# Half-length spectra, keys exchanged by transfers, and looser waits around the cross attention, in a two-block network kernel

### Which function is being tuned?

```python
def memory_cross_attention(hn, mem_n, w_q, w_kv, w_o):
    q = (hn @ w_q).reshape(b, s, H_X, HEAD_DIM)
    kv = (mem_n @ w_kv).reshape(b, m, 2, H_X, HEAD_DIM)
    ...
    return o @ w_o

def long_conv(u, filt):
    length = u.shape[1]
    uf = jnp.fft.rfft(u.astype(jnp.float32), n=2 * length, axis=1)
    kf = jnp.fft.rfft(filt, n=2 * length, axis=0)
    return jnp.fft.irfft(uf * kf[None], n=2 * length, axis=1)[:, :length]

def apply_axial_rope(x, cos, sin):
    xr1, xr2, xc1, xc2 = jnp.split(x.astype(jnp.float32), 4, axis=-1)
    out = jnp.concatenate([xr1 * cr - xr2 * sr, xr1 * sr + xr2 * cr,
                           xc1 * cc - xc2 * sc, xc1 * sc + xc2 * cc], axis=-1)

def retention_mixer(h_lat, h_ctx, w_in, w_out, logit_f, logit_b, rope_cos, rope_sin, ctx_out):
    # q, k, v, g = split(h @ w_in); q and k of x are rotated by apply_axial_rope, those of the context are not
    ...
```

### What was edited?

- The positions of the signal and of the filter taps are dealt into even and odd ones, and only half of the frequencies are transformed: one product for the even and one for the odd positions, each into a bank of its own. ScalarE copies the even part out, and VectorE makes the two halves of the frequencies as sum and difference of both parts. A fourth bank joins the three.
- For the keys of the retention the exchange of partition halves is two transfers that ScalarE begins, of the copy that it has made, in place of the product; the bank is free with that copy. The sign moves into the sine table.
- Around the cross attention two fences go: TensorE waits for the last query copy, and the output projection for each part of the attention's output. That projection takes its weights as blocks of 2 by 1024; more weights are prepared beside the norm.
- Smaller shifts of place: the filter network's layers and sines are placed apart, the context's norm starts later, a crossing norm applies one more tile earlier, branch work of the first block is dealt out faster, and a part of the retention's output projection is held back behind the next head.

```diff
@@ -52,7 +52,7 @@
     for m in range(128):
         b, d = m // 64 * 64, m % 64
         rot32[b + (d + 32) % 64, m] = -1.0 if d < 32 else 1.0
-        rot64[(m + 64) % 128, m] = -1.0 if m < 64 else 1.0
+        rot64[(m + 64) % 128, m] = 1.0
...
         ang = (q[:, None] * inv[None, :]).astype(f32).astype(np.float64)
-        parts += [np.cos(ang).T[pick], np.sin(ang).T[pick]]
+        parts += [np.cos(ang).T[pick], np.sin(ang).T[pick] * np.where(np.arange(128) < 64, -1.0, 1.0)[:, None]]
...
-    w = 2.0 * math.pi * (np.arange(NT) + 0.5) / 512.0
+    w = 2.0 * math.pi * (np.concatenate([np.arange(128), 255 - np.arange(128)]) + 0.5) / 512.0
     ph = np.arange(NT)[:, None] * w[None, :]
+
+    def halves(a):
+        return a[:, 0:128].reshape(128, 256)
+
     out["dft"] = np.concatenate(
-        [tiled(np.cos(ph)), tiled(np.sin(ph)), tiled(np.cos(ph.T) / 256), tiled(np.sin(ph.T) / 256)], axis=1).astype(f32)
+        [halves(np.cos(ph)), halves(np.sin(ph)), tiled(np.cos(ph.T) / 256), tiled(np.sin(ph.T) / 256)], axis=1).astype(f32)
...
-    out["win"] = tiled(np.exp((-tl * np.abs(deltas)).astype(f32).astype(np.float64))).astype(f32)
+    out["win"] = np.exp((-tl * np.abs(deltas)).astype(f32).astype(np.float64)).reshape(128, 1024).astype(f32)
...
-HYENA = (3, 4, 5)
+HYENA = (3, 4, 5, 7)
...
+def halved(nk, n):
+    return nk if nk < 3 and nk * n <= 1024 else (nk + 1) // 2
...
@@ -442,13 +450,14 @@
         self.prepare(AHEAD)
         for m in range(n // P):
             yield
-            self.catch_up()
+            if T > NT:
+                self.catch_up()
             evacuate(m, (name, m))
...
@@ -524,8 +533,7 @@
                 self.norm_sums(Ns[0])
             elif v == ("second set", 1):
                 self.norm_spread(Ns[0]["name"], [Ns[0]])
-                next(lat)
-                next(lat)
+                self.some(lat, 3)
             elif v == ("second set", 2):
...
+        values = self.project_n(("vx", l), self.io["w_kv_x"][l], 256, 256, mp, 2, lambda nb, m, f: self.keep(f, self.A[:, kv + 512 + m * NT:kv + 768 + m * NT], m % 2), group=(0, 7), ahead=1)
         qx, hi, lo = 4096, 5120, 5632
         run(self.project_t(("qx", l), self.io["w_q_x"][l], 0, 256, h, lambda m, f: self.keep(f, self.A[:, qx + m * NT:qx + (m + 1) * NT], 1, 0.125)))
-        self.fence()
+        self.await_queries(l)
         ox = self.pair(("ox", l), hi, lo, 2, NT)
-        ox.parts = lambda c: []
         rings = self.pair_rings(("x", l), PAIR_C, 3, 2, 256)
+        ox.parts = lambda c: [rings[2].freed(2 * c + 1)]
         units = []
         for r in range(2):
             for t in range(2):
...
         self.pipeline(units, values, 5, put_off=False)
-        self.fence()
+        self.prepare_beside()
         nf = self.norm(("ffn", l), NORM1, NT)
-        run(self.project_t(("o_x", l), self.io["w_o_x"][l], 0, 1024, ox, self.add_x(1.0, nf), group=WIDE, hurry=True))
+        run(self.project_t(("o_x", l), self.io["w_o_x"][l], 0, 1024, ox, self.add_x(1.0, nf), group=WIDE, wide=1024, hurry="rounded"))
         h = self.H1(("h ffn", l))
-        self.next_norm(nf, self.xl, h, gain=self.cl("norm_ffn", 8 * l, 8))
+        self.prepare_beside(True)
+        self.norm_sums(nf)
+        self.norm_spread(nf["name"], [nf])
+        h.norm = nf["name"]
+        self.norm_apply(nf, self.xl, h, gain=self.cl("norm_ffn", 8 * l, 8), then=lambda c: c == 3 and self.prepare_beside())
...
@@ -677,7 +689,7 @@
 
     def context_norm(self, pair):
         N = self.half_norm(1)
-        for c in range(6):
+        for c in range(13):
             yield
         self.await_context()
         for c in range(8):
@@ -812,7 +824,7 @@
         self.meet(rotated)
         beside = chain(ups("a", 0, gb, **few), gates("b", 0, gb, **few), ups("b", 0, gb, **few),
                        gates("a", 1, gb, **few), ups("a", 1, gb, **few), gates("b", 1, gb, **few), ups("b", 1, gb, **few))
-        self.pipeline(branch_units("c"), beside, 8)
+        self.pipeline(branch_units("c"), beside, 160 / 13)
         chosen = self.note()
...
         for n, _ in enumerate(self.project_t("k na", w, 512, 512, h, lambda m, f: self.normed(f, A[:, KA + m * 512:KA + (m + 1) * 512], self.cl("k_gain"), sqb, rsb))):
-            if n in (14, 23):
-                self.filter_layer(n // 23)
+            if n in (8, 26):
+                self.filter_layer(n // 26)
+            if n == 20:
+                self.filter_sine(0)
         for n, _ in enumerate(self.project_n("v na", w, 1024, 512, h, 4, lambda nb, m, f: self.keep(f, A[:, VA + m * 512:VA + (m + 1) * 512], m % 2))):
-            if n == 6:
+            if n == 5:
+                self.filter_sine(1)
+            if n == 9:
                 self.filter_layer(2)
-            if n == 22:
+            if n == 17:
+                self.filter_sine(2)
+            if n == 21:
                 self.filter_end()
...
@@ -913,10 +931,11 @@
         both.parts = lambda c: [] if c < 4 else [("cat2", c - 4, 0), ("cat2", c - 4, 1)]
         self.await_gains(i, 2)
         out = self.project_t("even out", self.io["even_out_2"][0], 0, 1024, both, self.add_sets(i, 5, N), group=(0, 1, 2, 6, 3, 4), hurry=True, apart=True)
-        for n in range(2):
-            self.spectra(1, n)
+        for kind in range(2):
+            self.spectra(1, kind)
         self.products(0)
         self.products(1)
+        self.await_outputs(rings[2])
         for _ in range(11):
             next(out)
         self.inverse(0, cat2, ctb)
@@ -931,11 +950,11 @@
             self.turn_z(2 * s)
             self.turn_z(2 * s + 1)
             yield
-        for n in range(2):
-            self.filter_spectra(n)
+        for kind in range(2):
+            self.filter_spectra(kind)
             yield
-        for n in range(2):
-            self.spectra(0, n)
+        for kind in range(2):
+            self.spectra(0, kind)
             yield
 
     def odd(self, i, h, N):
...
-        run(self.project_t("q r", w, 0, 1024, h, lambda m, f: self.axial(f, A[:, QR + m * NT:QR + (m + 1) * NT], m, rawb, tmpb), a=0, b=NT))
+        run(self.project_t("q r", w, 0, 1024, h, lambda m, f: self.axial(f, A[:, QR + m * NT:QR + (m + 1) * NT], m, rawb, tmpb), a=0, b=NT, group=(0, 1, 2, 3, 4, 6)))
...
@@ -971,9 +990,10 @@
             if hd < 3:
                 next(units[hd + 1])
             next(units[hd])
-            if hd > 0:
-                run(self.ret_part(hd - 1, add))
+            part = self.ret_part(hd - 1, add) if hd > 0 else iter(())
+            self.some(part, 20 if hd == 3 else 32)
             run(units[hd])
+            run(part)
             if hd < 2:
...
+    def await_queries(self, l):
+        self.e.wait_ge(*self.after(("free", (("qx", l), 1))))
...
+    def await_outputs(self, ob):
+        self.e.wait_ge(*self.after(ob.freed(15)))
+
     def turn_z(self, s):
         f = ("z turn", s)
         out = self.fresh(f, HYENA)
         self.e.wait_ge(*self.after("z"))
         for m in range(4):
-            mm = self.turn(out[:, m * P:(m + 1) * P], self.A[:, 16384 + m * 512 + s * P:16384 + m * 512 + (s + 1) * P])
+            at = 16384 + m * 512 + s // 2 * NT
+            mm = self.turn(out[:, m * P:(m + 1) * P], self.A[:, at:at + NT].rearrange("p (t h) -> p h t", h=2)[:, s % 2, :])
         mm.then_inc(*self.mark(("full", f)))
 
     def filter_layer(self, n):
...
-            lt = A[0:64, SIN + m * P:SIN + (m + 1) * P]
+            lt = A[0:64, SIN:SIN + NT].rearrange("p (t h) -> p h t", h=2)[:, m, :]
...
-    def forward(self, f, src, kind, n, ready):
-        out = self.fresh(f, HYENA)
-        for m in range(2):
+    def forward(self, f, src, kind, ready):
+        for m, part in enumerate(("even", "odd")):
+            out = self.fresh((part, *f), HYENA)
             self.e.wait_ge(*self.after(ready(m)))
-            mm = self.e.matmul(out[:, :], self.A[:, DFT + kind * 512 + m * 256 + n * P:DFT + kind * 512 + m * 256 + (n + 1) * P], src(m), start=m == 0, stop=m == 1)
-        mm.then_inc(*self.mark(("full", f)))
-
-    def filter_spectra(self, n):
+            o = DFT + kind * 256 + m * P
+            self.e.matmul(out[:, :], self.A[:, o:o + P], src(m), start=True, stop=True).then_inc(*self.mark(("full", (part, *f))))
+
+    def filter_spectra(self, kind):
         self.e.wait_ge(*self.after("dft"))
-        for kind in range(2):
-            self.forward(("filter spectrum", kind, n), lambda m: self.taps(2 * kind + m), kind, n, lambda m: ("filter taps", m))
-
-    def spectra(self, s, n):
+        self.forward(("filter spectrum", kind), lambda m: self.taps(2 * kind + m), kind, lambda m: ("filter taps", m))
+
+    def spectra(self, s, kind):
         ZT = 18432
-        for kind in range(2):
-            self.forward(("spectrum", kind, s, n), lambda m: self.A[:, ZT + (2 * s + m) * 512:ZT + (2 * s + m + 1) * 512], kind, n, lambda m: ("free", ("z turn", 2 * s + m)))
```

(111 more changed lines are left out.)

### What did one profiled run look like?

How to read it: one execution, slowest core, us unless ns; L and a number is a source line. 1 busy time by engine, 2 the same in 40 slices (tenths; PEclk the granted TensorE clock), 3 DMA queues, 4 the chain that set the end, 5 groups by cost and what they waited for, 6 DMA issues and landing times.

```text
span 3086.7 us, 56068 instructions
## 1 busy us (share of the span) xinstructions
PE 2971.6 (96%) x23406; PEld 2812.4 (91%) x23406; DVE 1969.2 (64%) x3267; ACT 1273.5 (41%) x2195; POOL 219.0 (7%) x311
## 2 busy tenths in 40 slices
PE   8999899999998999999989999999999998999999
PEld 7888799988888999999968799999999998887899
DVE  5675687567668857776676556565666655444655
ACT  4454554445555453223535243123522234234543
POOL 1310000021000000000011200000000001000000
PEclk9999999999999999999999999999999999999999
DMA  6434466533546735544321124443344443242454
GB/s 204 132 111 158 142 226 232 168 118 113 171 141 210 246 125 202 187 166 155 116 72 56 42 97 162 164 141 134 124 158 164 136 138 110 85 156 81 138 191 130
DMA packets 245473, 447.71 MB, mean 145 GB/s; under 512 B 14483, under 2 KB 87076, under 8 KB 244452
## 3 DMA queue, kind: packets, MB, share of 16 engines
q1 hardware_dynamic: 239584, 430.79, 42.3%
q10 hardware_dynamic: 5636, 13.33, 1.3%
HBM read 443.01 MB, written 1.05 MB: 144 GB/s over the span
## 4 chain that ended last, share of the span: by engine, by line
PE 83%; DVE 9%; ACT 4%; issue 2%; POOL 1%; DMA 0%; ACTq 0%; DVEq 0%; SPq 0%; POOLq 0%
PE ps L1305 64%; DVE split L2086 3%; ACT split L1772 2%; PE ps L1382 2%; PE ps L1384 2%; PE ps L1383 2%; DVE A L2083 1%; PE ps L1260 1%; PE ps L1482 1%; PE ps L1210 1%; PE ps L1506 1%; PE ps L1335 1%; PE ps L1339 1%; PE ps L1336 1%; DVE AR L2086 1%
## 5 line engine op out<-in xcount | busy, mean ns | idle before, releaser
L1305 PE MATMUL ps<-AR,split 128*128 128x256 f32 x18576 | 2239.0, 281 | 21.1 <-DVE A L2083 5.4
L1305 PEld LDWEIGHTS ps<-AR,split 128*128 128x128 f32 x18576 | 2184.9, 189 | 65.8 <-issue 33.3
L2086 DVE TENSOR_TENSOR split<-raw,split 128x1024 fp32r<-128x1024 f32 (+2 forms) x728 | 809.9, 1150 | 603.0 <-ACT split L1772 594.6
L1772 ACT ACTIVATE split<-raw 128x1024 fp32r<-128x1024 f32 (+2 forms) x728 | 685.8, 986 | 785.7 <-PE ps L1305 693.0
L2370 DVE SCALAR_TENSOR_TENSOR junk<-A,cb 128x1024 bf16<-128x1024 f32 x144 | 175.7, 1220 | 39.9 <-DMA A<-w_modT 37.8
L2086 DVE TENSOR_TENSOR AR<-A,AR 128x256 fp32r<-128x256 f32 (+2 forms) x292 | 144.7, 496 | 57.4 <-ACT A L1819 34.4
L2370 DVE SCALAR_TENSOR_TENSOR A<-A,cb 128x1024 f32<-128x1024 f32 x144 | 175.5, 1219 | 0.0
L2614 POOL TENSOR_TENSOR A<-A 128x256 f32<-128x256 f32 x57 | 42.0, 737 | 1669.9 <-ACT A L1788 1655.8
L1841 ACT ACTIVATE AR<-A 128x256 fp32r<-128x256 f32 (+1 forms) x132 | 68.4, 526 | 196.7 <-DVE A L2209 196.7
L2083 DVE SCALAR_TENSOR_TENSOR A<-A,ps 128x256 f32<-128x256 f32 (+1 forms) x196 | 95.3, 506 | 64.1 <-ACT A L1837 51.0
L1837 ACT ACTIVATE A<-ps 128x256 f32<-128x256 f32 (+1 forms) x132 | 63.2, 489 | 134.2 <-PE ps L1305 131.0
(11 more groups left out here) (248 smaller groups left out, 2561.3 us busy)
## 6 DMA issues: line engine op xcount, KB each, us to landing
A<-w_modT SPq DMA_DIRECT2D x144, 512.0 KB, 4.1
raw<-w_in SPq DMA_DIRECT2D x120, 512.0 KB, 4.2
raw<-w_gu SPq DMA_DIRECT2D x80, 512.0 KB, 5.1
raw<-ffn_a_in SPq DMA_DIRECT2D x80, 512.0 KB, 4.5
raw<-ffn_b_in SPq DMA_DIRECT2D x80, 512.0 KB, 4.4
raw<-ret_in SPq DMA_DIRECT2D x48, 512.0 KB, 4.4
raw<-w_down SPq DMA_DIRECT2D x44, 512.0 KB, 4.7
raw<-ffn_a_out SPq DMA_DIRECT2D x44, 512.0 KB, 4.4
```

The source lines that it names most:

```text
L1305: mm = e.matmul(out[:, s:s + NT], wt[:, c, m_], xs(k0 + c, a + s, a + s + NT), start=first and part + s == 0, stop=last and part == 2 and ...
L1772: e.activation(hi, self.raw_view(q), ACT.Copy).then_inc(*self.mark(("w hi", q)))
L2086: return self.e.tensor_tensor(out, v, hi.bitcast(F32), ALU.subtract)
```

### How long did it take before?

| | before |
|---|---|
| median of three executions | 3096.16 us |
| the profiled execution | 3088.47 us |
| its span on the core | 3086.7 us |
| mean granted TensorE clock | 0.983 of full |
| TensorE busy (matmul) | 2971.6 us, 96% |
| VectorE busy | 1969.2 us, 64% |
| ScalarE busy | 1273.5 us, 41% |
| GpSimd busy | 219.0 us, 7% |
| share of TensorE in the chain that ended last | 83% |

### What did the forecast say?

TensorE, busy 96% of the span, was taken as the bound. Terms 10.7 + 5.7 + 10 + 4 + 3 - 4 = 29.4 us off 3096 gave 3067; the forecast was 3065 us, between 3036 and 3092.

### What happened to the run time?

The edit saved 1.1% of the run time.

The kernel after takes 3043.89 us (median of 20 executions, 3018.11 to 3069.60). Twenty executions of the kernel before have a median of 3079.01 us. The ratio is 0.9887, with a 95% interval of 0.9864 to 0.9909: 35.1 us less, between 28 and 42. The change is faster, beyond its uncertainty. The forecast was 3065 us, and the median of three executions that it started from, 3096, lies 17 us above the median of all twenty.

What follows compares the result with a forecast made beforehand.

Steps and rivals of the forecast that it cites:

- the direction and the bound: Whole kernel: faster, since TensorE, busy 96% of the span with 83% of the last-ending chain, bounds it; 0.90 for within 2%.
- all other shifts of place: Smaller moves of work other than the filter's sines, put together at 3 us saved.
- The halved transforms of the long convolution: Forward transforms, 48 product records of 21.4 us together: half of them go, 10.7 us saved.
- The penalty: Behind the last transform: VectorE's four more operations and a longer wait before the inverse, less its earlier end, cost 4 us.
- The cross attention's looser waits and earlier weights: Cross attention's output projection to feed-forward: 3 us of waits and 2 us of clock in each layer, 10 us saved.
- The filter's sines placed apart: First filter and modulation step: about 4 us taken back of the 9.1 us that it waits.
- The keys' exchange by transfers: Retention's exchange products: the keys' half goes, 4.7 us, and perhaps 1 us of wait; 5.7 us saved.
- The feared way to the slow side: Late key transfers hold up ScalarE and weight splitting; TensorE loses about 5 us on each of eight key tiles; near 3115 us.

### Why was the forecast wrong?

Right were the direction and the bound: TensorE carries 83% of the chain before and 84% after. Wrong was the size. The forecast took 29.4 us off a median of three executions, 3096, and rounded down to 3065; twenty executions put the kernel before at 3079. So 3065 is only 14 us or 0.5% below the kernel before, and the change brought 35.1 us or 1.1%. That the measured 3043.89 us still lies between the 3036 and 3092 that were given, and that the sum of 29.4 us lies near 35.1, is luck: one term was 13 us too small and another 7 us too large.

The main cause of the outcome is the rate at which the gate and up projections of the first block are dealt out beside the third attention branch, 160/13 steps in place of 8. The step that failed is the one that put this, with all other shifts of place, at 3 us; this one alone gave some 16. Set alone in the kernel before, this one number gave a ratio of 0.9948 (0.9905 to 0.9991); undone alone in the kernel after, it took the ratio from 0.9887 to 0.9983 and the profiled span from 3047.5 to 3062.7 us. From the start of the third branch to the memory keys' projection, the two layers took 144.3 and 140 us in the two traces at the old rate and 135.3 and 133.3 in the six at the new, some 16 us in all. The mechanism: at the old rate, TensorE idled 3.9 us in each layer between the steps of the attention units, waiting for VectorE to scale the attention weights, while products of the filling projections that could have run there came behind the units. At the new rate some 140 more of these products ran between the steps in layer 0, and TensorE never waited there. Idle time is not the whole of it: TensorE's busy time in the two stretches fell too, by 3.6 and 1.6 us. In the 12 us that hold the longest wait of layer 0, 2.7 us, the clock was granted at 0.86 of full on average, and after the change at 1.00. The Trainium skill says in "TensorE: Matmul & The Clock Gate", Part 1, that the clock falls to half speed when the engine has been idle and comes back when it is busy; by that rule, idle time is paid for more than once. The trace agrees in layer 0; in layer 1 the clock stayed at 1.00 around a wait of the same 2.7 us, and why the busy time fell there is open.

The halved transforms of the long convolution were put at 10.7 us for their products, and 4 us were taken off for VectorE's sums and differences and a longer wait before the inverse. The products gave 10.2 us of busy time. The penalty did not come: that wait went from 4.3 to 3.4 us. With the full transform, the stage up to the end of the mixer's output projection took 102.9 to 103.2 us in three traces against 88.6 to 92.4 in five; the transform is the second source, with 12.4 us on average where the forecast had 6.7 net.

The cross attention's looser waits and earlier weights were put at 10 us. They gave about 3 us: none to speak of in layer 0 (0.8) and 1.9 in layer 1. The forecast counted 2 us of clock for each layer on top of 3 us of waits. The norm's sums, which waited 4.9 us in each layer, still waited 3.0 us, and two waits for VectorE grew in layer 0 from 1.0 and 0.2 us to 1.6 and 1.3. TensorE's idle time in the 30 us up to the feed-forward fell there only from 8.1 to 7.5 us. The granted clock rose there from 0.83 to 0.89, and in layer 1 from 0.77 to 0.84.

The filter's sines placed apart were put at 4 us, out of 9.1 us that the forecast read as waits of the first filter and modulation step. They are waits of the product that sums the squares of a key tile: in the longest, 6.3 us, ScalarE's squaring came late, since ScalarE had stood 12.2 us in front of the first sine. With the sines apart these waits did fall, from 9.1 to 1.0 us. But the first filter layer moved ahead too, from step 14 to step 8 of the key projection, and there TensorE waited 5.9 us for the filter's weights to land. Back at step 14 that wait was gone. In the sum the new places gave nothing: up to the last projection of the convolution, 203.0 us on average against 201.8.

The keys' exchange by transfers was put at 4.7 us of product time and 1 us of waits. With the products put back, the stretch of the rotations took 69.7 us against 66.5 and 66.6 in two kernels with the transfers and the same pace of TensorE (its products come at one of two paces, 113 or 118 ns each; the last section tells of it). That is 3.1 us, so the mechanism is right and the term too large. The same stretch took 66.6 us in the kernel before, so other parts of the change gave it all back; a new wait of 3.3 us for VectorE in the queries' projection stands there, and its cause was not isolated. From the feed-forward's end to the value projection's end, the kernels with the transfers take 189.4 us on average (186.9 to 191.9) and the two without any of this 187.4 and 188.1: the retention's projections as a whole got some 2 us longer. The feared way to the slow side, transfers that land late and hold up ScalarE, did not happen: they took 2.4 us from issue to landing by the median, and within a group of tiles the next exchange began 2.7 us later.

One more shift in the same term of 3 us had a price of its own. The end of the third part of the retention's output projection is held back behind the next head. With it TensorE's wait for VectorE's rounding was 0.8 us in place of 3.4, and the stage of the four heads took 133 to 135 us in six traces, against 137.8 and 136.8 in the two without. That is 3.4 us on average; it was read from the traces and not undone alone. Nor were the later start of the context's norm and the earlier tile of the crossing norm.

Together: 16 for the dealing, 12 for the transform, 3 for the cross attention, 3 for the heads, -1 for the filter and -2 for the retention's projections come to 31 us, of 35.1 (28 to 42) measured.

### What carries over to other kernels?

When a bundle of changes is forecast, look up the stretch of every shift of place before giving it a price, the one-number edits first: an idle gap beside a long run of filler work that comes after it is time to be had, and a rate is all that it takes. An earlier place for a step is safe only when its own inputs are there, so look at when its transfers land. And find out in the code what a waiting line computes before giving its wait a name. With a spread of 52 us in three executions, a forecast of 1% should be made as a ratio.

### What did the runs show of the hardware that was not expected?

TensorE runs the same unbroken run of products at one of two paces, and which one does not follow from the code of that run. The three feed-forwards of 2880 products with both token sets have no idle time and a granted clock of 1.00 in all traces, and yet each takes either 326.40 or 339.20 us. Two stretches of the kernel before:

```profile
1836.44:2175.64 339.20, 339.20 (x2883) 339.20 (x2882) 206.23 (x300) 89.63 (x115) 4.42 (x6) 1.00 0.45 150
1161.97:1488.37 326.40, 326.40 (x2883) 326.40 (x2882) 226.11 (x334) 90.88 (x118) 4.43 (x6) 1.00 0.51 173
```

The same two of the kernel after have it otherwise, and its third is fast where that of before is slow:

```profile
1141.14:1480.34 339.20, 339.20 (x2882) 339.20 (x2882) 226.06 (x334) 90.94 (x118) 4.44 (x6) 1.00 0.50 166
1820.00:2159.20 339.20, 339.20 (x2882) 339.20 (x2882) 206.22 (x300) 89.79 (x115) 4.43 (x6) 1.00 0.45 151
2197.18:2523.58 326.40, 326.40 (x2883) 326.40 (x2882) 207.18 (x301) 90.29 (x117) 4.43 (x6) 1.00 0.47 159
```

That is 113.3 or 117.8 ns for a product of 256 columns (the length over 2880), held evenly: four pieces of 80 us of the fast run above hold 708 or 709 products each, and four of the slow one 681 or 682. The second run is slow in the kernel before and fast (326.40 us) in the one that differs from it by the dealing rate alone, which acts over 900 us earlier. Over the eight traces 11 of the 24 runs are fast and 13 slow, and the last output projection took 174.09 us in seven traces and 180.92 in one, that of the kernel before. Three runs that differ by 12.8 us each and one by 6.8 would spread executions over 45 us, which is near the 51 and 54 us over which the executions of the two kernels lie; so this is the likely source of their spread, but what picks the pace was not found. Which pace each execution outside the eight traces had was not recorded. It also means that two traces may be compared by their spans only where their paces are alike: 6.8 of the 39.2 us between these two is pace.
